# Narrow products between wide ones, low parts on VectorE alone, and other places for transposes in the expert loops

## The chip, the cores and the metric

The kernel runs on one core of a Trainium2 chip. The metric is the time of one execution in microseconds on the device; the time before is the median of three.

## The reference

Two layers of a decoder on x (256 tokens x 1024) with 256 memory tokens, all in float32. Each layer: a mixer, cross-attention into the memory, and a grouped mixture of 16 experts, each followed by `x <- LayerNorm(alpha * x + f(x))`. Cut to what the change touches:

```python
# layer 0, mixer: one input projection, gated-DeltaNet heads beside dilated attention heads
qkv, z, beta_in, a_in, qkv_d = split(x @ w_in)
qkv = silu(causal_dwconv(qkv, conv_w))             # 4 taps; q, k, v: 4 heads x 128
q, k = l2norm(q) * 128 ** -0.5, l2norm(k)          # sums of squares over 128 features
beta = sigmoid(beta_in)                            # 4 columns
g = -exp(a_log) * softplus(a_in + dt_bias)         # 4 columns, then cumsum per chunk
# delta rule: inverse of (I + strict lower part of (beta k k^T decay)), then states and outputs
# experts: top 2 of 16 by a softmax router, weights renormalised
y = y + gates[:, e:e+1] * ((silu(xt @ w_gate[e]) * (xt @ w_up[e])) @ w_down[e])    # for 16 experts
```

## The kernel before, in words

The function `trunk_steps` writes out a list of steps in three segments: everything up to layer 0's experts, everything between the two layers' experts, and the end. Every engine goes through the same list and does its own part of each step it takes (`TAKES`, `takes`). `at(engine, step)` is a wait until that engine has finished its part; `done` counts one up. The order of the list is thus the order of work on each engine, and an engine that waits in one step starts nothing behind it. TensorE's steps take the eight banks of PSUM in turn; a step waits until the step eight before it was emptied.

**Products in parts.** Most projections are computed from two parts of each operand: `high` is the value rounded by a copy, `low` the rest. For weights this is the step `w_split`, which `with_weight_splits` puts into the list ahead of an earlier product: ScalarE copies 8 x 256 columns of a ring slot into `w_high` (L1127), and the difference goes to `ring_low`. For the five `qkv` splits, VectorE computes k-blocks 0 to 3 of it (L1611) and GpSimd k-blocks 4 to 7 (L839); for all others VectorE computes all. `w_high` has two buffers, so a split waits for the product two before it. A wide step (`by_feature_split`, `by_token_split`, records of L1746) is 2 x 8 x 3 = 48 matmuls of 256 columns: low x high, high x high and high x low for each k-block. `split_parts` waits for the parts.

**The projections.** `qkv` steps (3 slots x 2 halves) are followed by ScalarE's first tap (L995), VectorE's other taps (L1439, six operations a step) and `silu` (L1001). `ba` is x @ w_in's 8 columns for beta and a: 16 products (32 records) of 8 columns, then three small operations on VectorE (L1412 to L1416). `gates` is exponentials and a logarithm on ScalarE and then small operations on VectorE. `cumsum` is one product with a triangular matrix (L2078). `sumsq`: GpSimd squares q and k, TensorE makes 16 products (32 records) of one column with a vector of ones (L2072), ScalarE takes the logarithm (L1003). `cols` makes the per-token factors of these. `levels` builds masks on VectorE in four pieces. Then come `rowg`, `rowh`, `gram`, `qk` and the block masks.

**The inverse** doubles in rounds k = 1 to 6: GpSimd masks a block (`blk`, L848), TensorE computes `inv_v`, ScalarE copies it, TensorE computes `inv_u` and `inv_x`, VectorE subtracts them (L1493). Steps of the attention heads (`heads`: scores, probabilities, transposes, and transposes of the memory, `memT`) stand between `inv_v` and `inv_u` in each round.

**The experts.** A batch of four experts (two pairs) gets its tokens by products with one-hot matrices (`gather`, 32 records of 256 columns for four chunks), a pair computes gate and up products (`up_product`, L1845, 64 records), `hid = silu(gate) * up` on VectorE (L1274), its transposes (`hidden_T`), the transposes of the gate weights (`gated_T`), a copy of the former by ScalarE (L901), and the down product (L1854, 32 records). The result of a pair is added to the tokens in the next pair: `scattered` (four products of 512 columns, into banks 4 to 7) and `add_out` on VectorE (L1253). `hidden_T` goes to bank 4 (odd pairs) or 2, `gated_T` to 5 or 3, the down products to 6 and 7. Odd pairs also gather for the next batch. `pair(p, odd, b)` is written once for each engine and run in a loop. SyncE issues the loads of expert weights (6 MB each) as buffers come free: six ring slots, and three more places for odd pairs.

## Time and profile before

| | |
|---|---|
| Time, median of 3 (lowest to highest) | 1025.56 us (1025.44 to 1026.41) |
| The profiled execution: time, span | 1025.98 us, 1024.1 us |
| Mean granted clock of TensorE | 0.982 |
| TensorE busy | 961.9 us (94%) |
| VectorE, ScalarE, GpSimd busy | 440.0, 266.2, 48.6 us |
| Moved by DMA | 281.00 MB, mean 274 GB/s |

The span is the time from the first to the last instruction; 1.88 us lie around it. The granted clock is 1 at 2.4 GHz and 0.5 at 1.2 GHz. A matmul of plain float32 shows as two records. The first segment's projections lie from 20 to 100 us, the inverse from 110 to 160, the expert loops from 356 to 568 and from 799 to 1010 us.

### The profile page before, as it was taken

What the parts mean: (1) busy time and instruction counts of PE and PEld (TensorE: products, weight loads), DVE (VectorE), ACT (ScalarE), POOL (GpSimd) and SP (SyncE); (2) the same over time, 40 slices, a digit from 0 to 9 for tenths busy, and PEclk for the clock granted to TensorE, in tenths of its full rate; (3) what the DMA queues carried; (4) which work ended last, traced back from release to release, by engine and by line L of the source; (5) the groups of instructions that cost most, each with busy time, mean ns of one, the idle gap of its engine ahead of it and who ended that gap; (6) DMA issues with size and microseconds to landing.
All of it is one profiled execution on the core that took longest, in us unless ns stands there. A gap on an engine that the chain in (4) does not pass through costs nothing.

```text
span 1024.1 us, 13486 instructions
## 1 busy us (share of the span) xinstructions
PE 961.9 (94%) x5436; PEld 636.8 (62%) x5436; DVE 440.0 (43%) x777; ACT 266.2 (26%) x415; POOL 48.6 (5%) x56
## 2 busy tenths in 40 slices
PE   6899899999999899999998999999999899999994
PEld 6899896489975734343433799769955443434332
DVE  4665665445444433222221665655345332322216
ACT  3553437323421311111110433223312111111100
POOL 3230320000000000000000000000000000000000
PEclk9989999999999999999999999999998999999997
DMA  9935300544429299999999974408349699999991
GB/s 344 337 110 168 121 1 1 205 165 164 164 85 405 110 384 425 423 423 427 422 424 411 389 262 169 164 1 318 135 187 388 243 404 426 421 427 423 424 422 50
DMA packets 67496, 281.00 MB, mean 274 GB/s; under 512 B 6092, under 2 KB 6516, under 8 KB 42868
## 3 DMA queue, kind: packets, MB, share of 16 engines
q1 hardware_dynamic: 65200, 273.88, 67.5%
q10 hardware_dynamic: 2244, 6.38, 1.6%
q8 instruction: 38, 0.62, 0.2%
q14 instruction: 14, 0.11, 0.0%
HBM read 279.20 MB, written 1.05 MB: 274 GB/s over the span
## 4 chain that ended last, share of the span: by engine, by line
PE 84%; DVE 5%; ACT 4%; DMA 3%; issue 2%; POOL 1%; SPq 0%; DVEq 0%; ACTq 0%; POOLq 0%
PE ps L1746 41%; PE ps L1845 20%; PE ps L1854 11%; PE ps L1752 4%; PE ps L2191 2%; PE ps L1757 2%; DMA ring<-in_moe_w_down 2%; PE ps L2178 2%; DMA ring<-in_ab_w_in 1%; ACT split L1127 1%; DVE ring_low L1611 1%; ACT arena L901 1%; POOL ring_low L839 1%; PE ps L2033 1%; PE ps L2072 0%
## 5 line engine op out<-in xcount | busy, mean ns | idle before, releaser
L1746 PE MATMUL ps<-split 128*128 128x256 f32 x1312 | 240.4, 286 | 6.8 <-POOL ring_low L839 4.5
L1746 PEld LDWEIGHTS ps<-split 128*128 128x128 f32 x1312 | 205.2, 192 | 8.8 <-issue 5.6
L1845 PE MATMUL ps<-ring,hT 128*64 128x512 f32 x640 | 169.4, 595 | 0.0
L1746 PE MATMUL ps<-split,ring_low 128*128 128x256 f32 x496 | 141.3, 285 | 0.0
L1854 PE MATMUL ps<-ring,arena 128*64 128x512 f32 x512 | 114.1, 596 | 12.5 <-ACT arena L901 8.7
L1845 PE MATMUL ps<-arena,hT 128*64 128x512 f32 x384 | 113.3, 597 | 4.4 <-issue 4.4
L1611 DVE TENSOR_TENSOR ring_low<-ring,split 128x2048 fp32r<-128x2048 f32 (+1 forms) x41 | 92.2, 2254 | 56.6 <-ACT split L1127 56.6
L1274 DVE TENSOR_TENSOR arena<-arena,ps 128x512 f32<-128x512 f32 x16 | 17.3, 1080 | 192.8 <-PE ps L1845 192.8
L1845 PEld LDWEIGHTS ps<-ring,hT 128*64 128x64 f32 x640 | 56.2, 138 | 70.3 <-issue 70.1
L1746 PEld LDWEIGHTS ps<-split,ring_low 128*128 128x128 f32 x496 | 95.7, 193 | 0.0
L1127 ACT ACTIVATE split<-ring 128x2048 fp32r<-128x2048 f32 x41 | 77.9, 1908 | 58.6 <-PE ps L1746 53.2
L1854 PEld LDWEIGHTS ps<-ring,arena 128*64 128x64 f32 x512 | 36.7, 137 | 78.5 <-issue 70.6
L1845 PEld LDWEIGHTS ps<-arena,hT 128*64 128x64 f32 x384 | 36.6, 138 | 77.6 <-issue 77.6
L1228 DVE SCALAR_TENSOR_TENSOR outp_parts<-ps,arena,outp_parts 128x512 fp32r<-128x512 f32 x32 | 24.0, 751 | 94.7 <-ACT outp_parts L909 94.7
L1746 PE MATMUL ps<-ring,arena 128*128 128x512 f32 x128 | 56.0, 593 | 0.8 <-DVE arena L1723 0.8
L909 ACT ACTIVATE outp_parts<-ps,arena 128x512 fp32r<-128x512 f32 x32 | 22.0, 687 | 111.9 <-PE ps L1854 111.9
L1752 PE MATMUL ps<-arena 128*128 128x128 f32 x360 | 45.0, 283 | 4.1 <-POOL arena L848 2.1
L854 POOL TENSOR_TENSOR arena<-arena,nexp 128x1 f32<-128x1 f32 x12 | 6.8, 571 | 864.1 <-DVE arena L1568 864.1
L1752 PEld LDWEIGHTS ps<-arena 128*128 128x128 f32 x360 | 42.9, 198 | 5.8 <-DVE arena L1486 2.3
L1746 PE MATMUL ps<-ring_low,split 128*128 128x256 f32 x160 | 45.6, 285 | 0.0
L1746 PEld LDWEIGHTS ps<-ring,arena 128*128 128x128 f32 x128 | 24.0, 190 | 29.7 <-issue 28.7
L1253 DVE TENSOR_TENSOR h<-h,ps 128x512 f32<-128x512 f32 x64 | 39.9, 676 | 3.6 <-PE ps L1746 3.6
(272 smaller groups left out, 1109.4 us busy)
## 6 DMA issues: line engine op xcount, KB each, us to landing
ring<-in_moe_w_down SPq DMA_DIRECT2D x64, 1024.0 KB, 13.2
ring<-in_moe_w_up SPq DMA_DIRECT2D x48, 1024.0 KB, 15.0
ring<-in_moe_w_gate SPq DMA_DIRECT2D x32, 1024.0 KB, 10.9
arena<-in_moe_w_gate SPq DMA_DIRECT2D x32, 1024.0 KB, 16.1
ring<-in_xa_w_kv SPq DMA_DIRECT2D x8, 2048.0 KB, 8.1
arena<-in_moe_w_up SPq DMA_DIRECT2D x16, 1024.0 KB, 19.5
ring<-in_ab_w_in SPq DMA_DIRECT2D x6, 2048.0 KB, 16.2
ring<-in_sc_w_in SPq DMA_DIRECT2D x6, 2048.0 KB, 21.7
```

The source lines that it names most:

```text
L909: nc.scalar.activation(outp_high[:, half * BANK:(half + 1) * BANK], ps[:, O_BANK + half, :], ACTF.Copy, scale=gslot).then_inc(high_out, 1)
L1127: done(nc.scalar.activation(w_high[i % 2], w, ACTF.Copy))
L1228: return V.scalar_tensor_tensor(outp_low[:, c], ps[:, O_BANK + half, :], gslot, outp_high[:, c].bitcast(F32), ALU.mult, ALU.subtract)
L1253: V.tensor_tensor(hv, hv, ps[:, Y_BANK + i, :], ALU.add).then_inc(added, 1)
L1611: done(V.tensor_tensor(low[:, k, :], w[:, k, :], w_high[i % 2][:, k, :].bitcast(F32), ALU.subtract))
L1746: ins = M(dst, a, b, start=i == 0, stop=i == len(pairs) - 1)
L1752: ins = M(dst[:, hd * P:(hd + 1) * P], stationary(hd), moving(hd), start=True, stop=True)
L1757: ins = nc.tensor.transpose(dst[:, i * P:(i + 1) * P], src, ident[:])
L1845: ins = M(b[r, :], xgT[:, k, o + j * SLOTS:o + (j + 1) * SLOTS], w[j][:, k, :], start=k == 0, stop=k == KD - 1)
L1854: ins = M(b[r, :], hidT[:, k, r], slot_of(l, 2, j)[:, k, half * BANK:(half + 1) * BANK], start=k == 0, stop=k == 3)
L2178: ins = M(b, src[:, k, t * P:(t + 1) * P], w[:, k, :], start=k == early(s)[0], stop=False)
L2191: ins = M(b, src[:, k, t * P:(t + 1) * P], w[:, k, :], start=False, stop=k == late[-1])
```

## The change

- `w_split` of the `qkv` steps: VectorE computes all eight k-blocks of the low part, GpSimd none.
- `ba` and `sumsq`: TensorE's steps of these names only wait; the products are issued between the matmuls of `qkv 2 1` and `vd 0` by `by_feature_beside` and `by_token_beside`, one narrow product after the first of each three wide matmuls. The last of them, which counts the narrow step as done, stands two matmuls before the end of the wide step.
- Order: `ba` moves behind `qkv 2 0`, `gates` behind `levels 0`, `cumsum`, `sumsq` and `cols` around `vd 0`. As `with_weight_splits` puts a split ahead of an earlier product, VectorE's order becomes `qkv 2 0`, `ba`, split of `qd 0`, `qkv 2 1`, split of `qd 1`, `levels 0`, `gates`, split of `vd 0`, `levels 1`, `cumsum`, split of `vd 1`, `vd 0`, `cols`, and ScalarE's `qd 0`, `silu 2 1`, `gates`, split of `vd 0`, `qd 1`, `sumsq`, split of `vd 1`, `cols`, split of `kd 0`.
- `d_scores 0` and two groups of `memT` move ahead of the first round of the inverse.
- One product of 512 columns (`warm 2`) stands ahead of the router's second product in layer 0.
- Expert loops: even pairs scatter parts 2 and 3, transpose `hid`, scatter parts 0 and 1, transpose the gate weights; odd pairs scatter, transpose `hid`, gather chunks 0 and 1, transpose the gate weights, gather chunks 2 and 3. ScalarE copies `hidT` before it takes the gathered chunks out.

```diff
@@ -123,16 +123,17 @@
-          ("ba",), ("silu", 1, 0), ("gates",), ("qkv", 2, 0), ("silu", 1, 1), ("qkv", 2, 1), ("cumsum",), ("silu", 2, 0), ("qd", 0),
-          ("silu", 2, 1), ("levels", 0), ("sumsq",), ("cols",), ("qd", 1), ("levels", 1), ("vd", 0), ("levels", 2),
+          ("silu", 1, 0), ("qkv", 2, 0), ("silu", 1, 1), ("ba",), ("qkv", 2, 1), ("silu", 2, 0), ("qd", 0),
+          ("silu", 2, 1), ("levels", 0), ("gates",), ("qd", 1), ("levels", 1), ("cumsum",), ("sumsq",), ("vd", 0), ("cols",), ("levels", 2),
...
-    heads = [[("d_scores", 0)],
-             [("d_probs", 0), ("d_scores", 1)] + memT[0:2],
+    a += [("d_scores", 0)] + memT[0:2]
+    heads = [[],
+             [("d_probs", 0), ("d_scores", 1)],
@@ -152,7 +153,7 @@
-    a += projected_normed(0, 1, ("xk", 1, 0)) + [("route", 0, 1), ("gain_scale", 0), ("route_soft", 0), ("xk", 1, 1),
+    a += projected_normed(0, 1, ("xk", 1, 0)) + [("warm", 2), ("route", 0, 1), ("gain_scale", 0), ("route_soft", 0), ("xk", 1, 1),
@@ -188,8 +189,6 @@
-    if step[0] == "w_split" and step[1][0] == "qkv":
-        return (ACT, DVE, POOL)
@@ -558,6 +557,11 @@
+        IN_ORDER, UPPER_FIRST = (0, 1, 2, 3), (2, 3, 0, 1)
+        def part_turn(l, p, i, order):
+            return turn(l, p, 4, order.index(i))
@@ -831,13 +835,6 @@
-                elif kind == "w_split":
-                    pool.wait_ge(*at(ACT, step))
-                    n, w, low = split_cols(step[1])
-                    k = slice(KD // 2, KD)
-                    done(nc.gpsimd.tensor_tensor(low[:, k, :], w[:, k, :],
-                                                 w_high[split_no[step[1]] % 2][:, k, :].bitcast(F32), ALU.subtract))
@@ -895,11 +892,11 @@
-                    if odd and not last(p):
-                        gather_out(b + 1)
...
+                    if odd and not last(p):
+                        gather_out(b + 1)
@@ -1245,10 +1242,10 @@
-                def add_out(p, parts=range(4)):
+                def add_out(p, parts, order=IN_ORDER):
                     for i in parts:
                         t, half = i % 2, i // 2
-                        dve.wait_ge(scatter_done, turn(l, p, 4, i))
+                        dve.wait_ge(scatter_done, part_turn(l, p, i, order))
@@ -1275,7 +1272,8 @@
-                        add_out(p - 1)
+                        earlier = IN_ORDER if odd else UPPER_FIRST
+                        add_out(p - 1, earlier, earlier)
@@ -1607,8 +1605,7 @@
-                        k = slice(0, KD // 2 if POOL in takes(step) else KD)
-                        done(V.tensor_tensor(low[:, k, :], w[:, k, :], w_high[i % 2][:, k, :].bitcast(F32), ALU.subtract))
+                        done(V.tensor_tensor(low, w, w_high[i % 2].bitcast(F32), ALU.subtract))
@@ -1777,6 +1774,52 @@
+            def ba_product(j):
+                t, k = divmod(j, KD)
+                b = ps[:, bank_of[("ba",)], :]
+                return M(b[:, t * 2 * NH:(t + 1) * 2 * NH], hT[:, k, t * P:(t + 1) * P], wba[:, k, :],
+                         start=k == 0, stop=k == KD - 1)
+            def sumsq_product(j):
+                t, i = divmod(j, 8)
+                return M(ps[:, bank_of[("sumsq",)], j:j + 1], sq[:, i, t * P:(t + 1) * P], ones[:, 0:1], start=True, stop=True)
+            def by_feature_beside(step, product):
+                high, low = split_parts(step)
+                b = ps[:, bank_of[step], :]
+                for i in range(2):
+                    c = slice(i * P, (i + 1) * P)
+                    for k in range(KD):
+                        at_i = b[:, i * T:(i + 1) * T]
+                        M(at_i, high[:, k, c], x_low[:, k, :], start=k == 0, stop=False)
+                        if i * KD + k < 2 * KD - 1:
+                            product(i * KD + k)
+                        else:
+                            done(product(2 * KD - 1))
+                        M(at_i, high[:, k, c], x_high[:, k, :], start=False, stop=False)
+                        ins = M(at_i, low[:, k, c], x_high[:, k, :], start=False, stop=k == KD - 1)
+                done(ins)
+            def by_token_beside(step, product):
+                high, low = split_parts(step)
+                b = ps[:, bank_of[step], :]
+                for t in range(NT):
+                    c = slice(t * P, (t + 1) * P)
+                    for k in range(KD):
+                        at_t = b[:, t * T:(t + 1) * T]
+                        M(at_t, x_high[:, k, c], low[:, k, :], start=k == 0, stop=False)
+                        if t * KD + k < 2 * KD - 1:
+                            product(t * KD + k)
+                        else:
+                            done(product(2 * KD - 1))
+                        M(at_t, x_high[:, k, c], high[:, k, :], start=False, stop=False)
+                        ins = M(at_t, x_low[:, k, c], high[:, k, :], start=False, stop=k == KD - 1)
+                done(ins)
@@ -1879,15 +1922,15 @@
-                def gathered(b):
+                def gathered(b, cs):
                     pe.wait_ge(onehot_out, batch(l, b, 1, 0))
-                    for c in range(4):
+                    for c in cs:
...
-                def scattered(p, parts=range(4)):
+                def scattered(p, parts):
@@ -1921,27 +1964,32 @@
-                    if not first(p):
-                        scattered(p - 1)
-                    if odd and not last(p):
-                        gathered(b + 1)
+                    if odd:
+                        scattered(p - 1, IN_ORDER)
+                        pe.wait_ge(added, part_turn(l, p - 1, 0, IN_ORDER))
+                    elif not first(p):
+                        scattered(p - 1, UPPER_FIRST[0:2])
                     pe.wait_ge(hid_out, turn(l, p))
-                    if odd:
-                        pe.wait_ge(added, turn(l, p - 1, 4, 0))
                     hidden_T(odd).then_inc(hid_turned, 1)
                     if odd:
-                        pe.wait_ge(added, turn(l, p - 1, 4, 1))
+                        if not last(p):
+                            gathered(b + 1, (0, 1))
+                        pe.wait_ge(added, part_turn(l, p - 1, 1, IN_ORDER))
+                    elif not first(p):
+                        scattered(p - 1, UPPER_FIRST[2:4])
                     pe.wait_ge(gated_out, turn(l, p))
                     gated_T(odd).then_inc(gated_turned, 1)
+                    if odd and not last(p):
+                        gathered(b + 1, (2, 3))
...
-                        pe.wait_ge(added, turn(l, p - 1, 4, 2))
+                        pe.wait_ge(added, part_turn(l, p - 1, 2, IN_ORDER))
                         down_product(l, 0).then_inc(down_done, 1)
-                        pe.wait_ge(added, turn(l, p - 1, 4, 3))
+                        pe.wait_ge(added, part_turn(l, p - 1, 3, IN_ORDER))
@@ -1949,7 +1997,7 @@
-                            pe.wait_ge(added, turn(l, p - 1, 4, 2 + half))
+                            pe.wait_ge(added, part_turn(l, p - 1, 2 + half, IN_ORDER if odd else UPPER_FIRST))
@@ -1962,7 +2010,7 @@
-                gathered(0)
+                gathered(0, range(4))
@@ -2029,7 +2077,7 @@
-                        for k in range((2, 4)[step[1]]):
+                        for k in range((2, 4, 1)[step[1]]):
@@ -2038,10 +2086,8 @@
-                        for t in range(NT):
-                            ins = chain(b[:, t * 2 * NH:(t + 1) * 2 * NH],
-                                        [(hT[:, k, t * P:(t + 1) * P], wba[:, k, :]) for k in range(KD)])
-                        done(ins)
+                    elif step == ("qkv", 2, 1):
+                        by_feature_beside(step, ba_product)
@@ -2060,6 +2106,8 @@
+                    elif step == ("vd", 0):
+                        by_token_beside(step, sumsq_product)
@@ -2067,11 +2115,6 @@
-                        for t in range(NT):
-                            for i in range(8):
-                                ins = M(b[:, 8 * t + i:8 * t + i + 1], sq[:, i, t * P:(t + 1) * P], ones[:, 0:1],
-                                        start=True, stop=True)
-                        done(ins)
```

## Rows read from the trace of the kernel before

**Rows 1.** The page's chain that ended last, by engine.

```profile
PE 84%; DVE 5%; ACT 4%; DMA 3%; issue 2%; POOL 1%; SPq 0%; DVEq 0%; ACTq 0%; POOLq 0%
```

**Rows 2.** Timeline of TensorE, 20 to 70 us: start, length, line, operation, count, idle time before.

```profile
20.58 0.47 PE L1746 MATMUL ps<-split 128*128 128x256 f32 x2 [1.67 <-ACT split L1127]
...
35.17 0.47 PE L1746 MATMUL ps<-split 128*128 128x256 f32 x2 [2.92 <-POOL ring_low L839]
...
40.96 3.79 PE L1746 MATMUL ps<-wba,hT 128*128 128x8 f32 x32
...
44.60 0.78 PE L1746 MATMUL ps<-split 128*128 128x256 f32 x2
...
53.53 0.48 PE L1746 MATMUL ps<-split 128*128 128x256 f32 x2 [1.60 <-POOL ring_low L839]
...
59.32 0.28 PE L2078 MATMUL ps<-arena,upto 128*128 128x8 f32 x2
...
59.46 0.48 PE L1746 MATMUL ps<-split 128*128 128x256 f32 x2
...
65.25 4.15 PE L2072 MATMUL ps<-ones,arena 128*128 128x1 f32 x32
...
69.27 0.78 PE L1746 MATMUL ps<-split 128*128 128x256 f32 x2
```

**Rows 3.** Timeline of GpSimd, a half of a low part.

```profile
31.41 3.40 POOL L839 TENSOR_TENSOR ring_low<-ring,split 128x1024 fp32r<-128x1024 f32 x1 [8.69 <-ACT split L1127]
```

**Rows 4.** Timeline of VectorE, 19 to 60 us.

```profile
19.26 4.54 DVE L1611 TENSOR_TENSOR ring_low<-ring,split 128x1024 fp32r<-128x1024 f32 x2
...
42.28 3.07 DVE L1439 SCALAR_TENSOR_TENSOR arena<-ps,par,arena 128x255 f32<-128x255 f32 x6 [3.10 <-ACT arena L995]
...
45.27 0.16 DVE L1412 COPY arena<-ps 128x16 f32<-128x16 f32 x1
...
56.77 2.43 DVE L1611 TENSOR_TENSOR ring_low<-ring,split 128x2048 fp32r<-128x2048 f32 x1 [0.60 <-ACT split L1127]
```

**Rows 5.** Timeline of ScalarE, 27 to 70 us.

```profile
27.61 1.28 ACT L1001 ACT_TABLE_LOAD   x1
...
33.72 1.91 ACT L1127 ACTIVATE split<-ring 128x2048 fp32r<-128x2048 f32 x1
...
69.44 0.27 ACT L1003 ACTIVATE arena<-ps,small 128x16 f32<-128x16 f32 x1 [1.57 <-PE ps L2072]
```

**Rows 6.** Stretches: busy PE, PEld, DVE, ACT, POOL; granted clock, DMA share, GB/s.

```profile
44.00:48.00 4.00, 4.00 (x23) 4.00 (x23) 1.78 (x7) 2.10 (x6) 0.00 (x0) 0.57 1.05 388
...
68.00:72.00 4.00, 4.00 (x21) 4.00 (x22) 0.65 (x5) 2.47 (x6) 0.00 (x0) 0.52 0.00 0
...
112.00:116.00 4.00, 3.21 (x15) 3.24 (x16) 0.28 (x1) 0.60 (x1) 2.83 (x3) 0.57 0.00 0
...
340.00:344.00 4.00, 4.00 (x19) 3.51 (x20) 2.26 (x12) 2.16 (x3) 0.00 (x0) 0.66 0.01 4
...
784.00:788.00 4.00, 3.53 (x17) 3.46 (x18) 1.40 (x3) 0.33 (x2) 0.00 (x0) 0.62 1.02 428
```

**Rows 7.** Timeline of TensorE, behind the projections and in the inverse.

```profile
100.53 1.95 PE L1752 MATMUL ps<-upto,arena 128*128 128x128 f32 x16
...
112.79 3.54 PE L1752 MATMUL ps<-arena 128*128 128x128 f32 x16 [2.09 <-POOL arena L848]
...
127.60 2.02 PE L1752 MATMUL ps<-arena 128*128 128x128 f32 x16 [0.15 <-DVE arena L1493]
```

**Rows 8.** Timeline of TensorE in the expert loops.

```profile
400.36 7.09 PE L1854 MATMUL ps<-ring,arena 128*64 128x512 f32 x32 [0.55 <-ACT arena L901]
...
989.02 0.61 PE L1845 MATMUL ps<-arena,hT 128*64 128x512 f32 x1 [2.07 <-issue]
```

**Rows 9.** Stretches of the two expert loops, columns as in rows 6.

```profile
364.00:556.00 192.00, 183.20 (x900) 78.09 (x896) 55.94 (x92) 24.69 (x41) 0.00 (x0) 1.00 1.01 423
...
805.00:985.00 180.00, 173.72 (x856) 74.44 (x854) 52.07 (x85) 24.10 (x40) 0.00 (x0) 1.00 1.01 421
```

## Prediction

> **What bounds the kernel now.** I read four views. The chain that ended last [rows 1] is 84% TensorE, so an edit counts where it moves TensorE's next start. The timelines of the engines [rows 2 to 5, 7, 8] then show which edits do. In the projections, wide products follow each other every 5.79 us (35.17 to 40.96) as long as both parts of their weights are there; TensorE loses time there in two ways. It waits for the low part of a weight: 1.67, 2.92 and 1.60 us [rows 2]; behind the last two stands GpSimd, which needs 3.40 us for half a tile [rows 3]. And the narrow products of `ba` (32 records, 3.64 us to the next wide one) and of `sumsq` (32 records, 4.02 us) stand alone; behind each the granted clock is low (0.57 and 0.52) although TensorE is busy all 4.00 us [rows 6]. The same is seen at the start of the inverse (0.57) and at the router's product of the first layer (0.66). Third, the stretches [rows 9]: through both expert loops the DMA share is 1.01 at 423 and 421 GB/s. The loops are bound by the arrival of expert weights; TensorE's small waits in them are not what ends them.
>
> **The change part by part.** I go down the first segment with the new order on every engine. An engine takes its steps in order, so a step behind a wait waits too. Units: a wide step 5.8 us back to back, 6.0 to its completion [rows 2]; a high part on ScalarE 1.9 us [rows 5]; a whole low part on VectorE 2.3 (it takes 2.43 at 56.77, the halves next to GpSimd 4.54 for two); three taps for two channels 3.07 [rows 4]; a table load 1.28 [rows 5].
>
> *Low parts by VectorE alone.* The first one now takes 2.3 us instead of half of it, from 19.26: TensorE starts `qkv 0 1` at 21.65, not 20.58 (+1.1). The next is ready in time. For `qkv 1 1` ScalarE's high part ends near 32.4 and VectorE's low part near 34.75: start 34.85, 0.3 earlier than 35.17. `qkv 2 0` then starts at 40.65, with no `ba` ahead of it and no slow clock: 4.0 earlier than 44.60. For `qkv 2 1`, taps of `qkv 1 1` end at 45.05 and the low part at 47.3: start 47.4, 6.1 earlier than 53.53. Up to here the change gains 6.1 us.
>
> *Narrow products inside wide ones.* What does such a product cost between wide ones? `cumsum` is the row for it: two records at 59.32, the next wide pair at 59.46, 0.14 later, and that pair is some 0.07 late itself, so 0.107 us per record, 3.4 us for 32. Alone they cost 0.114 (`ba`). So nothing of the narrow products' time is hidden; bounds are 0.07 (2.2 us) and 0.12 (3.8 us). I take 3.4, as `cumsum` stands just so, between wide products. The Trainium skill (TensorE: Matmul & The Clock Gate, "LDWEIGHTS (loading the stationary operand)") has a weight load last its columns over 1.2, 107 ns for 128, which the trace agrees with: each record, narrow or wide, brings a load of its own. The same page ("Step-by-step: what each phase is for") has the next weights load while a matmul runs, which would hide the narrow ones; the rival with hidden products below is this one.
>
> What this part mainly does is to make the results late. `ba` and `sumsq` are complete only at the end of the wide step that they are spread over, and a consumer that stands ahead of a split is now stuck until then. Three places:
>
> 1. VectorE has `ba`, then the low part of `qd 0`. `qkv 2 1` with `ba` ends at 47.4 + 5.8 + 3.4 = 56.6. VectorE then does three small operations of `ba` (0.16 for the first, some 0.2 with the gap behind it) and the low part (2.3): `qd 0` starts at 59.65. TensorE waits 2.9 us, and 0.2 more than the whole gain is gone (59.46 before).
> 2. ScalarE has `gates` (two table loads of 1.28 and four small activations, 3.3 us) ahead of the high part of `vd 0`. `qd 0` completes at 65.6; its copy and `silu 2 1` take 1.1, `gates` 3.3, the high part 1.9, to 72.0; VectorE's low part ends at 74.35. `qd 1` ends at 71.3, so TensorE waits some 2.9 and starts `vd 0` at 74.45. Before it started near 77.4 (the slow clock behind `sumsq`), so this is 3.0 ahead. (Both old starts are counted back from 100.53, where `rowg` follows `kd 1` [rows 7], by 5.8 a step.)
> 3. ScalarE has `sumsq` ahead of the high part of `vd 1`. `vd 0` with its narrow products completes at 83.8. Then Ln 0.25 [rows 5], high 1.9, low 2.3: `vd 1` starts at 88.3, a wait of 4.6 us. Before, it started near 83.2.
>
> Behind that, splits of `kd 0` and `kd 1` come just in time (within 0.5 us), and `rowg` starts at 105.7, not 100.5. This part together with the first: **+5.2 us**. Bounds: with 0.07 per record -2.4, with 0.12 +0.8.
>
> *Clock.* No row shows the mixture of narrow and wide products; I take it that full clock holds there. After the wait of 4.6 us I expect half clock on part of `vd 1`. Behind `sumsq` 0.52 over 4 us is a loss of 1.9; behind `ba` 0.57, a loss of 1.7, both at most; I take **+1.2**, bounds 0 and +3.8 (two such falls).
>
> *Filler ahead of the inverse.* `d_scores 0` and two groups of `memT` move into the wait of 2.09 us before `inv_v 1` [rows 7]. They are some 1.55 us of TensorE (four records for the scores, two of them twice as wide, and eight for `memT`, as 14 at some 0.11 us each; the 16 at 100.53 take 1.95 with the end of the last), so they fit, and the mask product on GpSimd that ends this wait does not come later. `inv_v 1`, 3.54 us at half clock, would take the 2.02 that `inv_v 3` takes at full clock: 1.35 after overlap. With the 1.55 that no longer stands in the first two rounds this is 2.9; VectorE, which ends the short wait before `inv_v 3`, runs its probabilities, scores and updates in order and keeps back some 0.55 of it. If the clock falls all the same, 1.0. I take **-2.35**, bounds -2.6 and -1.0.
>
> *The warm product* runs in TensorE's wait before `route 0 1`, costs nothing there, and may keep the clock up behind it. In that stretch 0.66 is granted over 4 us, 1.4 us of work lost [rows 6]. In the second layer such products stand there already, and 0.62 is granted all the same [rows 6]. I take **-0.7**, half; bounds 0 and -1.7.
>
> *Expert loops.* Transposes go ahead of half of the gathers or scatters, so ScalarE's copy is hidden. In an odd pair the down product at 400.36 had 0.55 us of idle time before it [rows 8]; now half of the gathers fill this, 0.6 gained. An even pair gains 0.3, for its transposes now wait for VectorE's product. With three of each per layer that is 2.7 us of TensorE per layer, 5.4 in all. At a DMA share of 1.01 [rows 9] this comes back as longer waits for weights at the last pairs: the 2.07 us at 989.02 [rows 8] becomes 4 or 5. So **0**, and **+0.1** for a clock that falls there somewhat earlier; bounds -5.4 and +1.
>
> Sum: 5.2 + 1.2 - 2.35 - 0.7 + 0.1 = +3.45. The profiled execution took 1025.98 us (span 1024.1 and 1.88 around it), 0.42 above the median of 1025.56. On the median: **1029.0 us**, +0.34%.
>
> **Rivals.**
> *The loops are bound by TensorE after all.* Their 5.4 us come through: -2.0 in all, 1023.6. For it speaks that TensorE is busy 183 of 192 us; against it the DMA share and that the waits at the ends are for weights. 0.10.
> *The narrow products are hidden* (loads included), the side of a faster kernel. Then the three waits start 3.4 earlier and the third also loses the 3.4 of its own: `rowg` at 99.0 (-1.5), with the filler and warm -4.6: 1021.0. It decides from where a narrow record costs under 0.03 us; `cumsum` speaks against it. 0.08.
> *The queues don't bite*: VectorE and ScalarE have slack that my walk misses, as where a split runs ahead, so the waits 1 to 3 add up to half. Then +5.2 becomes some 0: -1.8, 1023.8 to 1026. 0.15. Against it: each wait follows from the order of one engine.
> *The clock pays back or falls more*: same walk, but the clock falls behind all three waits and the filler saves nothing on it: +3.45 + 2.6 + 1.3, up to 1033. 0.10.
> My forecast has 0.57.
>
> **How the numbers follow.** From the terms' own bounds the likeliest case runs from 1026.5 to 1032. The range of 8 in 10 takes in half of the cases with slack: 1024.3 to 1032.0. This kernel's measurement tells 0.2% (2.05 us) from no change. Faster than 1023.5: half of the loop case, hidden products, a little of the slack case, 0.15. Within: the slack case, the low end of mine, 0.22. Slower than 1027.6: 0.63.
>
> **What would show it.** In the changed kernel: TensorE starts `qkv 2 1` near 47.4; behind it and behind `vd 0` idle times of 2.9 and 4.6 us, ended by VectorE's low parts, and one of 2.9 before `vd 0`; no halves on GpSimd; `inv_v 1` at full clock; `rowg` starts 5 to 6 us later than at 100.5. In the loops no wait for `hidT`, but longer waits for weights in the last pairs, and the same distance from the first gate product to the end. It would be wrong if the idle time behind `vd 0` were missing or if the loops got shorter.

## The result, and the profile after

| | before | after |
|---|---|---|
| Time, median of 7 runs on one chip (lowest to highest) | 1025.56 us (1024.56 to 1026.69) | 1038.41 us (1033.39 to 1043.08) |
| Ratio, 95% interval | | 1.0117 (1.0089 to 1.0146) |
| Profiled execution: time, span | 1025.98, 1024.1 us | 1038.41, 1036.6 us |
| Mean granted clock | 0.982 | 0.974 |

The change makes the kernel 1.2% slower, not 0.34%: 9.4 us beyond the forecast, and outside its range.

TensorE's timeline of the changed kernel, 19 to 140 us: start, length, line, operation, count, and in brackets the idle time before and what ended it. L1743 is a wide step (before L1746), L1797 the first product of `qkv 2 1` with `ba` inside it and L1803 a product of its last k-blocks, L1814 and L1820 the same for `vd 0` with `sumsq`.

```profile
19.46 0.77 PE L1743 MATMUL ps<-split 128*128 128x256 f32 x2 [2.74 <-issue]
...
46.87 0.36 PE L1797 MATMUL ps<-split 128*128 128x256 f32 x1 [1.08 <-ACT arena L992]
...
56.00 0.27 PE L1803 MATMUL ps<-split,ring_low 128*128 128x256 f32 x1
...
58.97 0.47 PE L1743 MATMUL ps<-split 128*128 128x256 f32 x2 [2.69 <-DVE ring_low L1608]
...
75.40 0.36 PE L1814 MATMUL ps<-ring_low,split 128*128 128x256 f32 x1 [3.14 <-DVE ring_low L1608]
...
90.91 0.41 PE L1820 MATMUL ps<-split 128*128 128x256 f32 x1
...
95.34 0.55 PE L1743 MATMUL ps<-ring_low,split 128*128 128x256 f32 x1 [4.01 <-DVE ring_low L1608]
...
115.23 1.95 PE L1749 MATMUL ps<-upto,arena 128*128 128x128 f32 x16
...
139.84 2.02 PE L1749 MATMUL ps<-arena 128*128 128x128 f32 x16 [0.43 <-DVE arena L1491]
```

The three waits are where the walk over the queues put them. The last row but one is `rowg`: 14.7 us later than in [rows 7]; the last row, `inv_v 3`, is only 12.2 later.

Two engines' timelines show why the low parts are late. VectorE, first the copy of `ba`, then the split of `qd 0`; then the split of `vd 1`:

```profile
55.98 0.17 DVE L1410 COPY arena<-ps 128x16 f32<-128x16 f32 x1 [5.96 <-PE ps L1781]
...
56.47 2.28 DVE L1608 TENSOR_TENSOR ring_low<-ring,split 128x2048 fp32r<-128x2048 f32 x1
...
92.84 2.29 DVE L1608 TENSOR_TENSOR ring_low<-ring,split 128x2048 fp32r<-128x2048 f32 x1 [16.28 <-ACT split L1124]
```

ScalarE, the logarithm of `sumsq` and behind it the high part of `vd 1`:

```profile
90.73 0.27 ACT L1000 ACTIVATE arena<-ps,small 128x16 f32<-128x16 f32 x1 [17.54 <-PE ps L1787]
90.90 1.90 ACT L1124 ACTIVATE split<-ring 128x2048 fp32r<-128x2048 f32 x1
```

A split whose weights are long there stands behind a small operation that waits for the last narrow product: VectorE idles 5.96 us, ScalarE 17.54, and TensorE idles afterwards.

The stretches of 4 us, columns as in [rows 6], show what the walk did not have:

```profile
60.00:64.00 4.00, 4.00 (x24) 4.00 (x23) 3.89 (x6) 0.00 (x0) 0.00 (x0) 0.57 0.90 339
...
72.00:76.00 4.00, 0.86 (x9) 0.80 (x8) 3.12 (x6) 1.19 (x2) 0.00 (x0) 1.00 0.66 183
76.00:80.00 4.00, 4.00 (x26) 4.00 (x25) 0.52 (x3) 0.00 (x0) 0.00 (x0) 0.64 0.91 346
80.00:84.00 4.00, 4.00 (x21) 4.00 (x20) 0.00 (x0) 0.00 (x0) 0.00 (x0) 0.50 0.00 0
84.00:88.00 4.00, 4.00 (x21) 4.00 (x20) 0.00 (x0) 0.00 (x0) 0.00 (x0) 0.50 0.00 0
88.00:92.00 4.00, 3.33 (x16) 3.03 (x15) 0.00 (x0) 1.27 (x2) 0.00 (x0) 0.50 0.00 0
92.00:96.00 4.00, 0.66 (x3) 0.69 (x4) 3.13 (x5) 3.97 (x6) 0.00 (x0) 0.50 0.00 0
96.00:100.00 4.00, 4.00 (x21) 4.00 (x21) 3.83 (x9) 0.32 (x1) 0.00 (x0) 0.50 0.00 0
100.00:104.00 4.00, 4.00 (x32) 4.00 (x32) 0.79 (x2) 0.11 (x1) 0.00 (x0) 0.87 0.00 0
```

TensorE goes into the wait before `vd 0` at full clock and comes out of it at full clock: its first product takes 0.36 us at 75.40. Some 2 us later the clock falls:

```profile
76.00:77.00 1.00, 1.00 (x11) 1.00 (x11) 0.52 (x3) 0.00 (x0) 0.00 (x0) 1.00 1.05 410
77.00:78.00 1.00, 1.00 (x7) 1.00 (x7) 0.00 (x0) 0.00 (x0) 0.00 (x0) 0.58 1.05 410
```

TensorE then runs at 1.2 GHz for some 24 us, to 101: the rest of `vd 0` with `sumsq` (the step lasts from 75.40 to 91.3, 15.9 us, where 5.8 for the wide and 3.4 for the narrow products at full clock would be 9.2), the next wait, and the first 5.7 us of `vd 1`. Ahead of `rowg` the clock loses 15.0 us of TensorE's time (4.00 times what is missing to 1.00, over the stretches from 20 us on), against 5.2 in the kernel before; 2.0 of the 15.0 fall on waiting and cost nothing. The Trainium skill (TensorE: Matmul & The Clock Gate, "HAM oscillation — how this bites in real kernels") describes this kind of loss, waits between blocks of products that make each next block start at the low clock. The trace agrees for `vd 1` (0.55 us for its first product at 95.34, clock 0.50); `vd 0` started at 1.00 and fell within it. By that section the penalty would return behind each wait; here it also lasted through a whole step. And not every wait brings it: in the kernel before, 2.92 us of waiting ahead of 35.17 [rows 2] left the clock at 1.00 from 32 to 40 us.

The loops: the first gate product of layer 0 starts at 368.39, before 356.02 (+12.4); that of layer 1 at 811.09, before 799.16 (+11.9); the span ends 12.5 later. So nearly all of the loss is made ahead of `rowg`. In the loops most of the waits for ScalarE's copy, as in [rows 8], are gone (weight loads of the down products waited 11.3 us for it in 17 places before, 3.6 in 5 after), and others stand at the last pairs:

```profile
516.34 3.65 PE L1897 MATMUL ps<-ring,arena 128*64 128x512 f32 x16 [0.98 <-DMA ring<-in_moe_w_down]
521.23 3.65 PE L1897 MATMUL ps<-ring,arena 128*64 128x512 f32 x16 [1.23 <-DMA ring<-in_moe_w_down]
...
558.06 0.73 PE L1888 MATMUL ps<-arena,hT 128*64 128x512 f32 x1 [2.51 <-issue]
...
570.67 5.37 PE L1897 MATMUL ps<-ring,arena 128*64 128x512 f32 x24 [1.02 <-DMA ring<-in_moe_w_down]
```

### The profile page after: what moved, and what is told of

The parts are those of the page before. It is cut to its first block, busy times and chain, and to the rows that moved or that the text cites. A ratio compares the mean times of both kernels' runs of the same rounds, so it can differ in the third digit from the quotient of the medians.

```text
span 1036.6 us, 13485 instructions
## 1 busy us (share of the span) xinstructions
PE 968.6 (93%) x5438; PEld 640.7 (62%) x5438; DVE 441.6 (43%) x777; ACT 263.5 (25%) x413; POOL 32.1 (3%) x51
## 4 chain that ended last, share of the span: by engine, by line
PE 76%; DMA 11%; DVE 6%; ACT 3%; issue 2%; SPq 1%; POOL 0%; DVEq 0%; ACTq 0%
PE ps L1743 38%; PE ps L1888 15%; DMA ring<-in_moe_w_down 11%; PE ps L1897 10%; PE ps L1749 3%; PE ps L1754 2%; PE ps L2234 2%; PE ps L2221 2%; DVE ring_low L1608 2%; DVE arena L1271 1%; ACT split L1124 1%; PE ps L1855 1%; SPq L653 1%; PE ps L1819 1%; PE ps L2081 1%
## 5 line engine op out<-in xcount | busy, mean ns | idle before, releaser
L1743 PE MATMUL ps<-split 128*128 128x256 f32 x1248 | 230.0, 287 | 7.6 <-DVE ring_low L1608 3.3
L1743 PEld LDWEIGHTS ps<-split 128*128 128x128 f32 x1248 | 196.6, 193 | 9.7 <-DVE ring_low L1608 5.6
L1743 PE MATMUL ps<-split,ring_low 128*128 128x256 f32 x480 | 136.4, 284 | 0.0
L1897 PE MATMUL ps<-ring,arena 128*64 128x512 f32 x512 | 116.3, 603 | 9.9 <-DMA ring<-in_moe_w_down 8.9
L1608 DVE TENSOR_TENSOR ring_low<-ring,split 128x2048 fp32r<-128x2048 f32 x41 | 93.7, 2289 | 68.6 <-ACT split L1124 68.6
L1743 PEld LDWEIGHTS ps<-split,ring_low 128*128 128x128 f32 x480 | 92.1, 192 | 0.0
L1743 PE MATMUL ps<-ring,arena 128*128 128x512 f32 x128 | 56.0, 593 | 0.8 <-DVE arena L1720 0.8
L1743 PE MATMUL ps<-ring_low,split 128*128 128x256 f32 x144 | 42.5, 295 | 4.0 <-DVE ring_low L1608 4.0
L896 ACT ACTIVATE arena<-ps 128x512 f32<-128x512 f32 x16 | 9.6, 599 | 142.0 <-PE ps L1754 142.0
L1743 PEld LDWEIGHTS ps<-ring,arena 128*128 128x128 f32 x128 | 24.0, 190 | 29.7 <-issue 28.7
```

The costliest lines, as they stand in the source:

```text
L1608: done(V.tensor_tensor(low, w, w_high[i % 2].bitcast(F32), ALU.subtract))
L1743: ins = M(dst, a, b, start=i == 0, stop=i == len(pairs) - 1)
L1897: ins = M(b[r, :], hidT[:, k, r], slot_of(l, 2, j)[:, k, half * BANK:(half + 1) * BANK], start=k == 0, stop=k == 3)
```

## The experiments

Each result is a median and a ratio to the kernel before, run on the same chip in the same session, with its 95% interval. In the table "S" is TensorE's first product with a split (`qkv 0 1`); it lies between 18.5 and 21.8 us in different profiles, whatever the edit, so distances from it are compared. "Lost" is the clock's loss ahead of `rowg`, counted as above. Distances and losses are those of one profiled execution each, and the medians those of 4 to 12.

| kernel | time, us | ratio | S to `rowg` | lost | `rowg` to experts |
|---|---|---|---|---|---|
| before | 1025.6 | 1 | 79.95 | 5.2 | 255.5 |
| after | 1038.41 | 1.0117 | 95.77 | 15.0 | 253.1 |
| `splits_first` | 1020.67 | 0.9941 | 77.88 | 1.4 | 253.1 |
| `narrow_alone` | 1018.72 | 0.9927 | 76.68 | 3.4 | 251.1 |
| `filled_wait` | 1039.65 | 1.0141 | 92.20 | 6.2 | 253.2 |
| `filled_both` | 1043.20 | 1.0173 | 93.09 | 3.0 | 251.4 |
| `sumsq_behind` | 1031.70 | 1.0060 | 93.55 | 13.7 | 251.4 |
| `all_splits_first` | 1026.07 | 0.9996 | 83.98 | 8.5 | 251.4 |
| `all_splits_alone` | 1025.24 | 0.9989 | 82.63 | 8.5 | 253.0 |
| `three_splits_beside` | 1018.99 | 0.9932 | 79.31 | 2.9 | 251.4 |
| `three_splits_alone` | 1021.23 | 0.9966 | 77.19 | 3.4 | 253.1 |
| `low_parts_only` | 1022.69 | 0.9958 | 77.05 | 3.4 | 254.0 |
| `filler_only` | 1021.56 | 0.9947 | 79.95 | 5.2 | 254.7 |
| `experts_only` | 1025.13 | 1.0005 | 81.21 | 6.8 | 255.1 |

### Is it the order of the queues?

`splits_first`: the changed kernel, and

```diff
+    for x, y in [(('w_split', ('qd', 0)), ('ba',)), (('w_split', ('vd', 0)), ('gates',)),
+                 (('w_split', ('vd', 1)), ('sumsq',))]:
+        a.remove(x)
+        a.insert(a.index(y), x)
```

> The changed kernel, but VectorE's and ScalarE's queues changed: the split of qd 0 stands ahead of ba, that of vd 0 ahead of gates, that of vd 1 ahead of sumsq. The narrow products stay inside the wide steps. Theory of the queue (late consumers hold up the splits, the idle time drops the clock, and the mixture of narrow and wide products doesn't bring it back): the waits of 2.7, 3.1 and 4.0 us go down to under 1 us each, the clock stays at 2.4 GHz from 47 to 97 us, rowg starts near 97 instead of 115, time near 1020 us. Rival (the mixture itself drops the clock): the waits go, but the clock falls in vd 0 with sumsq all the same, rowg near 104, time near 1027 us.

Measured: 1020.67 us, ratio 0.9941 (0.9921 to 0.9962). TensorE's timeline:

```profile
63.21 0.48 PE L1748 MATMUL ps<-split 128*128 128x256 f32 x2 [0.94 <-DVE ring_low L1613]
...
69.37 0.36 PE L2126 MATMUL ps<-arena,upto 128*128 128x8 f32 x2 [0.21 <-DVE arena L1427]
...
86.18 0.47 PE L1748 MATMUL ps<-split 128*128 128x256 f32 x2 [1.30 <-DVE ring_low L1613]
```

The waits shrink from 2.69, 3.14 and 4.01 to 0.94, 0.2 and 1.30 us, and the granted clock is 1.00 in every stretch from 24 to 136 us, with both mixtures in place. Three steps moved in a list turn 1.2% slower into 0.6% faster.

`narrow_alone`: the order of the changed kernel, but `ba` and `sumsq` by themselves.

```diff
-                    elif step == ("qkv", 2, 1):
-                        by_feature_beside(step, ba_product)
-                    elif step == ("vd", 0):
-                        by_token_beside(step, sumsq_product)
+ (in the steps ba and sumsq)  for j in range(2 * KD): ins = ba_product(j)   # or sumsq_product
```

> The changed kernel in its own order of steps, but ba and sumsq computed by themselves again, ahead of qkv 2 1 and vd 0. Theory of the queue: ba is done 9 us earlier relative to its wide step, so the wait before qd 0 goes; sumsq (4 us) fills the wait before vd 0; the wait before vd 1 goes. The clock falls behind each as in the kernel before (1.3 and 1.5 us). rowg near 97, time near 1020 us, faster than the kernel before. Rival (the new order of gates and cols is at fault, not where the narrow products stand): rowg stays later than 100 and the time above 1026 us.

Measured: 1018.72 us, 0.9927 (0.9903 to 0.9951); two waits for `ring_low` are left, 0.93 and 0.23 us. So the interleaving alone, in this order of steps, costs the difference to the changed kernel, some 20 us; the rest of the change is a gain.

### What is the long stretch at half clock?

`filled_wait`: the changed kernel with products that nothing reads in the wait before `vd 0`.

```diff
-  ("cumsum",), ("sumsq",), ("vd", 0)
+  ("cumsum",), ("warm", 3), ("sumsq",), ("vd", 0)
-                        for k in range((2, 4, 1)[step[1]]):
+                        for k in range((2, 4, 1, 7)[step[1]]):
```

> The changed kernel with seven products of 128x512 (some 3 us of TensorE work whose result is not used) in TensorE's wait before vd 0. The waits stay. Theory (the idle time drops the clock, and the mixture holds a high clock but doesn't raise a low one): the clock is at 2.4 GHz through vd 0 with sumsq, which takes 9.2 instead of 15.3 us, so the time falls by 6 us or more, to 1030 us or less. Rival (the mixture drops the clock by itself): vd 0 takes 12 to 15 us and the time stays near 1038 us.

Measured: 1039.65 us, 1.0141 (1.0084 to 1.0199). The clock did as expected: 1.00 from 64 to 88 us, all through `vd 0`, then 0.50 behind the wait before `vd 1` (4.30 us, not filled). The time did not, 1030 or less was expected: see below.

`filled_both`: the same, with nine more products as `("warm", 4)` ahead of `vd 1`.

> The changed kernel with products of 128x512 that write nothing of use in both late waits: 7 ahead of vd 0 and 9 ahead of vd 1. The waits for ring_low stay, hidden in time but not shortened; only the clock can change. Theory: clock at 1.00 from 64 us to the inverse; the row gates come 3 to 4 us earlier than with the first wait filled alone, thus 88 to 89 us behind TensorE's first split product (95.8 in the changed kernel, 92.2 with one wait filled), and the time is 1029 to 1031 us, if the weights behind layer 0's experts come in time. Rival: filling the first wait moved the loss elsewhere, and this one is again at 1038 us.

Measured: 1043.20 us, 1.0173 (1.0149 to 1.0197). TensorE's timeline, the products of the filling, and the start of `vd 0` between them:

```profile
72.33 6.26 PE L2081 MATMUL ps<-h,ident 128*128 128x512 f32 x14
...
78.03 0.68 PE L1814 MATMUL ps<-ring_low,split 128*128 128x256 f32 x1
...
87.65 7.89 PE L2081 MATMUL ps<-h,ident 128*128 128x512 f32 x18
```

and stretches of it:

```profile
76.00:80.00 4.00, 4.00 (x21) 2.57 (x20) 0.69 (x4) 0.00 (x0) 0.00 (x0) 1.00 0.95 361
80.00:84.00 4.00, 4.00 (x36) 4.00 (x36) 0.00 (x0) 0.00 (x0) 0.00 (x0) 1.00 0.01 4
84.00:88.00 4.00, 4.00 (x34) 3.84 (x34) 0.00 (x0) 0.50 (x2) 0.00 (x0) 1.00 0.00 0
```

The mixture holds the full clock when no long wait stands ahead of it: `vd 0` now takes 9.6 us (78.03 to 87.65), 6.3 less than the 15.9 of the changed kernel. My fillings were mis-sized: a float32 product of 512 columns is two records of some 0.44 us, so they lasted 6.26 and 7.89 us where 3.1 and 4.3 were to be filled. VectorE's low parts were complete at 75.24 and 91.90; the products held `vd 0` and `vd 1` back some 2.8 and 3.6 us beyond that. So `rowg` came 93.1 us behind S, not 88 to 89, and only 2.7 us earlier than in the changed kernel; without the overhang it would be some 9 (worked out, not run). What took the total above the changed kernel lies elsewhere: in both filled kernels layer 0's experts start 3.5 to 4.4 us earlier than after, and layer 1's 3.6 to 4.4 later. Behind layer 0's experts, where the changed kernel goes on with the next products on `memT` at 581.81 without a wait, `filled_both` has this row on TensorE:

```profile
584.00 6.30 PE L1743 MATMUL ps<-memT,ring 128*128 128x256 f32 x16 [5.44 <-DVE arena L1566]
```

The products wait for VectorE's statistics of the norm, whose values they don't use, and the clock is 0.50 over 580 to 588 us; `filled_wait` waits 3.28 us at the same place. An added step shifts the turn of the PSUM banks for all later steps, which fits this; that it is the cause was not tried and stays open.

`sumsq_behind`: the changed kernel, with the 32 narrow records of `sumsq` together ahead of `vd 0`'s last wide product.

```diff
-                        if t * KD + k < 2 * KD - 1:
-                            product(t * KD + k)
-                        else:
-                            done(product(2 * KD - 1))
                         M(at_t, x_high[:, k, c], high[:, k, :], start=False, stop=False)
+                        if t * KD + k == 2 * KD - 1:
+                            for j in range(2 * KD):
+                                ins = product(j)
+                            done(ins)
```

> The changed kernel with one edit: the 32 narrow products of sumsq go out together behind the wide ones of vd 0 (ahead of its last), in place of one between each three. All waits of the changed kernel should stay: 2.7, 3.1 and 4 us ahead of qd 0, vd 0 and vd 1. If it is the mixture that keeps TensorE at half clock once it is entered low, then the clock rises within vd 0 (1.00 by 88 us), the loss ahead of the row gates falls by some 5 us, and the time is 1033 us (1031 to 1035). If the waits alone do it, the clock stays at 0.50 to 100 us and the time stays at 1038 us.

Measured: 1031.70 us, 1.0060 (1.0041 to 1.0080). The waits before the same three steps are 2.68, 3.13 and 4.42 us, as in the changed kernel. `vd 0` begins at 80.37 in this profile:

```profile
80.00:84.00 4.00, 3.63 (x17) 3.66 (x18) 1.36 (x8) 0.00 (x0) 0.00 (x0) 0.50 1.05 403
84.00:88.00 4.00, 4.00 (x28) 4.00 (x28) 0.00 (x0) 0.00 (x0) 0.00 (x0) 0.76 0.14 46
88.00:92.00 4.00, 4.00 (x39) 4.00 (x37) 0.00 (x0) 0.00 (x0) 0.00 (x0) 1.00 0.00 0
```

Wide products alone bring the clock back within the step; from `vd 0` to `vd 1` it is 16.4 us in place of 19.9, from `vd 1` to `rowg` 18.6 in place of 19.9, together 4.8. The same work behind waits of the same kind, in another order, is 6.7 us shorter in the median (5.8 by the ratios). So the mixture's part is some 5 us of the loss. One part of the expectation missed: the clock's loss ahead of `rowg` was to fall by 5 us and fell from 15.0 to 13.7, as in this execution, at 1036.95 us the longest of the six, the clock was low for longer behind S and behind the wait before `qd 0` (S to `vd 0` is 58.6 us, in the changed kernel 55.9).

`all_splits_first` and `all_splits_alone`: all six later splits one step earlier, and GpSimd's half kept for `qkv 0 1`; the second also has `ba` and `sumsq` by themselves.

```diff
+    for x, y in [(split qd 0, ba), (split qd 1, qkv 2 1), (split vd 0, gates),
+                 (split vd 1, sumsq), (split kd 0, sumsq), (split kd 1, levels 3)]: ...move x ahead of y
```

> The changed kernel with each of the six later weight splits put one step earlier in VectorE's and ScalarE's order (ahead of the gates, of sumsq's copy, of the levels), and GpSimd's half kept for the second piece of qkv alone, where VectorE is behind. The narrow products stay inside the wide ones. Theory: every wait for ring_low from qd 0 on is gone or under 0.5 us, the clock stays at 1.00 from 24 us to the inverse, the inverse starts some 3 us earlier than in the run with three splits moved, and the time is about 1017.3 us (1016 to 1019). Rival: the 1.3 us wait before vd 1 was covered by something else that is late next (the gates' copies), and the time is that of the run with three splits moved, 1020.7 us.

> The same as the run with all splits moved, but with the products of ba and sumsq each in a stretch by itself, behind their neighbours. If narrow products cost the same beside wide ones as by themselves (0.107 us a record) and the clock in the narrow stretch stays high, both runs take the same time within 1 us. If a stretch of narrow products alone lowers the clock (0.57 to 0.70 in such stretches of other runs), this one is 2 to 4 us slower, about 1020.9 us, and the clock's stretches show it beside ba and sumsq.

Measured: 1026.07 us, 0.9996 (0.9984 to 1.0007), and 1025.24 us, 0.9989 (0.9971 to 1.0006). My expectation missed: both lose what the three moves gain. The waits did go elsewhere, to `cumsum`, which takes its operand from the gates. That operand is not later than in `splits_first`: `cumsum` starts 49.4 us behind S, there 49.6. TensorE only comes to it 2.5 us earlier and waits in one piece. TensorE's timeline of the first:

```profile
69.91 0.36 PE L2135 MATMUL ps<-arena,upto 128*128 128x8 f32 x2 [2.52 <-DVE arena L1435]
```

and behind it the mixture from 70.28 to 86.5, at half clock but for its first 1.5 us or so; its stretches:

```profile
72.00:76.00 4.00, 4.00 (x21) 4.00 (x20) 1.70 (x1) 0.00 (x0) 0.00 (x0) 0.50 0.69 258
...
84.00:88.00 4.00, 4.00 (x20) 4.00 (x20) 0.00 (x0) 1.39 (x1) 0.00 (x0) 0.50 0.00 0
88.00:92.00 4.00, 4.00 (x33) 4.00 (x32) 3.38 (x8) 2.37 (x6) 0.00 (x0) 0.91 0.00 0
```

In the second, behind a wait of 2.50 us at the same place, 32 narrow records alone (69.98 to 76.5) and then wide ones:

```profile
76.00:80.00 4.00, 4.00 (x19) 4.00 (x20) 0.00 (x0) 0.00 (x0) 0.00 (x0) 0.50 0.00 0
80.00:84.00 4.00, 4.00 (x34) 4.00 (x33) 0.00 (x0) 0.00 (x0) 0.00 (x0) 0.93 0.00 0
```

With wide products alone behind the narrow ones the clock is back between 80 and 81 us, with the mixture between 88 and 89, some 2 us after its end. The same is seen as in `sumsq_behind`. Yet the two medians agree: the second also has `ba` by itself and loses clock there (0.81, 0.50 and 0.84 over 44 to 56 us).

### What the parts are worth

`three_splits_beside` is `splits_first` again; `three_splits_alone` has `ba` and `sumsq` by themselves.

> The kernel with three splits moved, once more, as the partner of the next run on the same chip: 1020.7 us (1019 to 1022), clock at 1.00 from 24 us to the inverse.

> Three splits moved, but the narrow products of ba and sumsq in stretches of their own. What the interleaving is worth where no stall disturbs it: theory A, narrow stretches alone lower the clock (0.57 and 0.52 in the kernel before, 3 to 5 us lost), so this run is 2 to 4 us slower than its partner, 1023 to 1025 us. Theory B, the interleaving is worth nothing: a narrow product costs 0.107 us in either place, and by itself it leaves ScalarE and VectorE time to finish the splits, so the two are within 1 us; the projections' stretch from TensorE's first product with a split to the row gates is 77 to 79 us in both.

Measured: 1018.99 us, 0.9932 (0.9908 to 0.9956), and 1021.23 us, 0.9966 (0.9951 to 0.9981). Without a stall the interleaving gains about 2 us, at the edge of what the intervals tell: the two intervals just overlap, so neither theory is decided. Both stretches from S to `rowg` were to be 77 to 79 us: 79.31 and 77.19. The profiles show one thing that speaks for theory A. With narrow stretches the clock loses 3.4 us around `sumsq` (0.74, 0.50 and 0.90 over 68 to 80 us); interleaved it loses nothing there, and its 2.9 us all lie at 20 to 28 us, ahead of every step that differs. From the end of `qkv 2 0` to `rowg` it is 51.6 us interleaved, 52.4 alone.

`low_parts_only`: the kernel before, with `takes` not giving a half of the `qkv` splits to GpSimd, and VectorE's slice whole.

```diff
-    if step[0] == "w_split" and step[1][0] == "qkv":
-        return (ACT, DVE, POOL)
```

> The kernel before with one edit: VectorE writes the whole low part of each projection weight, and GpSimd none. Narrow products, order of splits and of heads are those of before. If the low parts alone bring the stall (VectorE 2.3 us per piece, in a row of steps that it is bound to), the waits for ring_low before qd 0, vd 0 and vd 1 are there, each 1 to 3 us, and the products of ba and sumsq stand in front of them as cover, some 3.4 us each: the time is 1025 to 1031 us. If the weight splits were set by GpSimd's 3.4 us half, it is faster, 1022 to 1024 us. Stretches after each of the waits show whether a low clock that is entered by waiting ends within 8 us where no mixture of narrow and wide products follows; the other theory, that any three such waits cost 24 us at half clock, gives over 1035 us.

Measured: 1022.69 us, 0.9958 (0.9943 to 0.9974). TensorE waits 2.74 us before its first split product, as the forecast had it (+1.1), and the waits of 2.92 and 1.60 us [rows 2] for GpSimd are gone: in place of the first it waits 1.63 us for ScalarE, in place of the second 0.34 for `ring_low`, and ahead of `qd 0` 1.08 for ScalarE is new. With narrow products as cover the whole low parts do no harm.

`filler_only`: the kernel before, with

```diff
+    a += [("d_scores", 0)] + memT[0:2]
-    heads = [[("d_scores", 0)],
-             [("d_probs", 0), ("d_scores", 1)] + memT[0:2],
+    heads = [[],
+             [("d_probs", 0), ("d_scores", 1)],
```

> The kernel before with one edit: the products of d_scores 0 and the transposes of memT 0 and 1 stand ahead of the wait for the inverse in place of behind it. Nothing of the projections is changed. Theory: they fill a wait that the kernel before spends idle, so the inverse's later products start 2.4 us earlier, the experts too, and the time is 1023.2 us (1022.5 to 1024). Rival: the gain is taken back by waits for operands of the moved steps, 1025 to 1026 us.

Measured: 1021.56 us, 0.9947 (0.9928 to 0.9966). `rowg` starts at 100.48, before 100.53; `inv_v 3` at 125.09, before 127.60: 2.5 us. The median gained 4.4 us, the interval's near end 3.5, where 1022.5 to 1024 us was expected; what is beyond 2.5 no row explains. In the profiled execution, the longest of the five (1026.36), only 0.8 us are left at the experts: the clock lost 3.4 us over 336 to 348 us, 1.7 more than before.

`experts_only`: the kernel before, with the new order of the expert loops alone.

```diff
-                    if not first(p):
-                        scattered(p - 1)
-                    if odd and not last(p):
-                        gathered(b + 1)
+                    if odd:
+                        scattered(p - 1, IN_ORDER)
+                        pe.wait_ge(added, part_turn(l, p - 1, 0, IN_ORDER))
+                    elif not first(p):
+                        scattered(p - 1, UPPER_FIRST[0:2])
...
+                        if not last(p):
+                            gathered(b + 1, (0, 1))
```

> The kernel before with the new order in the expert loops alone. Theory (the loops are bound by the arrival of weights): 1025.6 us, within 0.5 us, with the waits for hidT gone and longer waits for weights in the last pairs. Rival (bound by TensorE): up to 5.4 us faster, 1020.2 us.

Measured: 1025.13 us, 1.0005 (0.9982 to 1.0028). Waits for weights at the last pairs take up what the loop saves; TensorE's timeline:

```profile
544.02 0.61 PE L1851 MATMUL ps<-arena,hT 128*64 128x512 f32 x1 [2.58 <-issue]
```

## Why the prediction was wrong, point by point

**Which way, and by which waits: right.** Slower, with waits that take the place of the ones removed. What made most of the loss is another matter, the clock behind them, below.

**Low parts by VectorE alone: right in the first step, less in the gain.** The first step starts 1.07 us later relative to TensorE's readiness (wait 2.74 against 1.67; forecast +1.1). `qkv 2 1` starts at 46.87, forecast 47.4, but in a profile in which TensorE was ready 2.2 us earlier (the loads and the products ahead of it, not an edit). Counted from S it is 27.4 us, forecast 25.75: 1.7 us of the gain are missing, 1.3 of them the low clock at 20 to 24 us.

**Narrow products: right in price.** `qkv 2 1` with `ba` lasts from 46.87 to 56.28, 9.4 us; less 6.0 for a wide step this is 3.4, or 0.107 per record. The rival with hidden products is out. The Trainium skill (TensorE: Matmul & The Clock Gate, "Step-by-step: what each phase is for") has the next weights load under a running matmul; for these pairs the measured price is that of a load each.

**The three waits: right.** 2.69, 3.14 and 4.01 us, forecast 2.9, 2.9 and 4.6, ended by VectorE's low parts. The rival in which the queues don't bite is out.

**Clock: the step that failed.** The text had "I take it that full clock holds there" for the mixture, and "half clock on part of `vd 1`", +1.2 with bounds 0 to +3.8. Take the forecast's 105.7 for `rowg`, which has no clock in it, and the 2.2 us of the earlier start off: 103.5. It started at 115.23, **11.7 us** later: 1.7 ahead of `qkv 2 1`, as above, and 10.1 from there to `rowg` (68.4 us, forecast 58.3), although the three waits are 0.6 shorter than forecast. In that second part the stretches lose 11.7 us of busy time (15.0 less 2.0 in waits less 1.3 at 20 to 24 us), so the clock explains it, to about an us. The experiments name two causes. The waits lower the clock: with splits moved it stays at 1.00 from 28 us on, with both waits filled from 64 on. And where it has fallen, the mixture doesn't raise it, whereas wide products alone do. I had weighed only the state in which the mixture holds the clock, which is real, and not asked what a wait ahead of it does, though the wait before `vd 0` stood in my own walk. The price of a fall was low too: 1.9 behind `sumsq` counted the stretch from 68 to 72 us alone, and the one from 72 to 76 is at 0.62, so that fall cost 3.4 us. The rival "the clock falls more" named up to 1033, with its falls still priced that way.

**Filler: right.** From `rowg` to `inv_v 3` 24.6 us, before 27.1: -2.46, forecast -2.35; the clock stays at 1.00 there.

**The warm product: missed in this profile, small.** -0.7 was forecast, half of the loss in [rows 6], and 0 measured: the one-hot products start 12.3 us later, the experts 12.4. The granted clock falls there all the same, 0.70 and 0.87 over 352 to 360 us, a loss of 1.7 us. Over all profiles the half was a fair price: the four kernels without the product all have the fall, of the ten with it five have none (`narrow_alone`, `filled_both`, `sumsq_behind`, `all_splits_first`, `three_splits_beside`). Those are the rows of the table with 251.1 to 251.4 from `rowg` to the experts; the other five have 253.0 to 253.2.

**Expert loops: right.** 0 in the changed kernel and in `experts_only`; the rival with 5.4 us is out.

The balance in the spans: 3.45 forecast, +10.5 for what came beyond the forecast up to `rowg` (11.7 less the 1.2 forecast for the clock), +0.7 for the warm product, -2.2 for the earlier start: +12.45; measured +12.5.

What stays open: which waits lower the clock (2.92 us before 35.17 in the kernel before did not, 2.93 at the same place in `experts_only` did, 0.63 over 32 to 36 us); why this kernel's runs spread over 10 us (1033 to 1043), where most others spread over 2 to 7, and the later start behind layer 0's experts in the filled kernels.

## What to carry to other kernels

Work spread through a long step is complete only at that step's end: before interleaving, look on each engine's queue for what stands behind its consumer, and move long-ready work ahead of it; here three moved steps were worth 18 us. Price a wait of TensorE by what follows it, not by its length alone: 10 us of waits brought 10 to 12 us of half clock here. And moving more than needed can gather several short waits into one long one at the next consumer; the fastest versions run move no split (`narrow_alone`, 1018.72, with the narrow products by themselves) or three of six (`three_splits_beside`, 1018.99).

## What the runs showed of the hardware

A mixture of three 256-column products and one narrow product (two records) per k-block held the full clock in `splits_first` and both filled kernels. Behind waits of 3.14 and 2.52 us, in the changed kernel and `all_splits_first`, the clock fell in its first 2 us and stayed at 0.50 for the 14 to 15 us that were left of it, though TensorE was busy throughout. Wide products alone were at 1.00 again within two stretches of 4 us in `sumsq_behind` and `all_splits_alone`. Waits of 2.5 to 3.1 us are no sure sign of a fall: 2.92 us in the kernel before and 2.74 ahead of the first split product in `low_parts_only` left the clock at 1.00, 2.93 in `experts_only` did not. A float32 product of 512 columns took two records of some 0.44 us, seven of them 6.26 us. A step of 32 narrow records by itself also lowered the clock in some executions (0.52, 0.57 [rows 6]) and not in others (1.00 around `ba` in `three_splits_alone`). With one product of 512 columns ahead of the router's second product the fall of the clock there was missing in five of ten profiles; without it the fall, 1.7 us or more, was there in four of four.
